# V products of the expert layers with V as the moving operand, sample tokens gathered by row

## The chip, the core and the metric

The kernel runs on one core of a Trainium2 chip. The metric is the device time of one launch in microseconds (us), lower is better. The kernel before takes 2223.47 us, the median of three runs.

## What is computed

A decoder step of two layers for 288 tokens: 256 prompt tokens and 32 sample tokens, 1024 features each, in float32. Each layer is a token mixer (layer 0 a recurrent block, layer 1 a convolution module) followed by a PEER layer, and the change lies in the PEER layers alone:

```python
q = (xt @ w_q).reshape(n_tok, 8, 2, 128)
s = einsum('thpc,hpkc->thpk', q, sub_keys)
sv, si = top_k(s, 16)
cand = sv[:, :, 0, :, None] + sv[:, :, 1, None, :]
best, pos = top_k(cand.reshape(n_tok, 8, 256), 16)
eidx = take_along_axis(cand_idx, pos)          # 128 of 16384 experts for each token
g = softmax(best)
act = gelu(einsum('ted,td->te', u_tab[eidx], x))
out = einsum('te,ted->td', g * act, v_tab[eidx])
```

Each token picks 8 x 16 experts. An expert has a row of 1024 numbers in `u_tab` and one in `v_tab`.

## The kernel before, in words

**Dense instead of gathered.** The kernel computes every expert for every token, and a gate that is zero for experts not picked takes the place of the gather. The 16384 experts lie in 128 tiles of 128. For a U tile TensorE makes the 128 x 288 block of `u . x`, ScalarE applies the gelu into `hidden[:, e, :]`, VectorE multiplies it by the gates, and the V products add `v^T . hidden` to the output.

**Slabs.** All weights come as one stream of 592 slabs of 128 x 1024 float32 (512 KB), 296 for each layer. SyncE loads slab n into one of two landing buffers (`land`, `LANDS = 2`, L401) as soon as the low part of slab n-2 has been taken. ScalarE rounds it to `w_hi` (`split`, L503), VectorE makes the rest `w_lo = land - w_hi` (L1328; for some slabs of the mixer GpSimd does, L456), and TensorE multiplies in three terms, hi.hi, lo.hi and hi.lo (`three_terms`, L784 to L786). `w_hi` and `w_lo` have four slots each, and ScalarE splits slab r+3 when TensorE is done with slab r-1. A slab is a U tile, or half of the output features (512) for two V tiles; so a layer has 128 U slabs and 128 V slabs, and each takes 24 products of 128 x 128 weights with 288 moving columns.

**Order of the slabs in a layer** (0 to 295): 0 to 39 the mixer and the queries; 40 to 129 U tiles 0 to 89; 130 to 167 V of tiles 0 to 37; 168 to 205 the other U tiles; 206 to 295 the other V slabs. `hidden` has 90 places, the last 38 U tiles take those that V has read. The output is summed over four passes (`PASSES`), each of 4 chunks of 128 features in PSUM banks 4 to 7, and `add_acc` (L1478) adds a pass to `x` at its end.

**Gates.** They are made by tokens, in three blocks of experts (38, 52 and 38 tiles) and 84 chunks of 12 or 8 tokens. For a chunk VectorE compares two index rows with an iota (`onehots`, L1450: a mask of tokens x tiles and one-hot rows of tokens x 128), multiplies the mask by three parts of the gate (L1455), TensorE multiplies one by the other in tiny bf16 products (`expand`, L844), and VectorE multiplies the result in PSUM into `hidden` (`apply`, L1467). A table, `ONEHOTS_AT`, says at which slab each chunk is made; it is expanded after the slab that follows and applied two slabs later. All gates of a block must be applied before its first V tile is rounded to `g_hi` (ScalarE, L703) and `g_lo` (VectorE, L1555).

**Program order on VectorE.** In the loop of slab r: apply, `g_lo` of slab r+1, `w_lo` of slab r+3, one-hots, sums. Nothing overtakes.

Of the kernel before, what the change touches and what calls it, by code (L numbers as in the profile page):

```python
# [37 lines left out]
HELD = 90  # L38
HS = 38
BLOCKS = ((0, HS), (HS, HELD), (HELD, HELD + HS))  # L40
# [19 lines left out]
def layer_slabs():  # L60

    slabs = [("IN", r, r - IN0) for r in range(IN_N)]
    slabs += [("OUT", r, r - OUT0) for r in range(OUT0, OUT0 + OUT_N)]
    slabs += [("Q", r, r - Q0) for r in range(Q0, Q0 + Q_N)]
    slabs += [("U", stream_u(e), e) for e in range(HELD)]
    parts = (("V", 0, 1, 0), ("V", 0, 0, 1), ("U", 2), ("V", 1, 0, 1), ("V", 1, 1, 2),
             ("V", 2, 1, 2), ("V", 2, 0, 3))
    for part in parts:
        lo, hi = BLOCKS[part[1]]
        if part[0] == "U":  # L70
            slabs += [("U", stream_u(e), e) for e in range(lo, hi)]
        else:
            slabs += [("V", stream_v(e, part[2]), e, part[3]) for e in range(lo, hi, 2)]
    return slabs


LAYER = layer_slabs()
SLABS = len(LAYER)
TOTAL = DEPTH * SLABS
PASSES = 4  # L80
PASS_HALF = (1, 0, 1, 0)
PASS_ENDS = [max(r for r, s in enumerate(LAYER) if s[0] == "V" and s[3] == p) for p in range(PASSES)]
PASS_STARTS = [min(r for r, s in enumerate(LAYER) if s[0] == "V" and s[3] == p) for p in range(PASSES)]
# [11 lines left out]
GTOK = (12, 8, 12)  # L95
GCH = [T // t for t in GTOK]
# [5 lines left out]
def gate_schedule():  # L102


    at = []
    for b in range(len(BLOCKS)):
        kind = [(s[0], s[2] // HELD * 2 + (s[2] % HELD >= HS)) if s[0] in "UV" else None for s in LAYER]
        made = max(r for r, k in enumerate(kind) if k == ("U", b))
        first = ROUTED if b == 0 else made + 1
        last = min(r for r, k in enumerate(kind) if k == ("V", b)) - 4  # L110
        if b == 1:
            first = min(r for r, k in enumerate(kind) if k == ("V", 0))
        room = [1.5 if LAYER[r][0] == "V" else 2.3 for r in range(first, last + 1)]
        total, done, r = sum(room), 0.0, first - 1
        for c in range(GCH[b]):
            while done <= total * c / GCH[b] and r < last:
                r += 1
                done += room[r - first]
            at.append(r)
    return at  # L120
# [9 lines left out]

X_OUT, X_ALL = 8, 8 + 4 * PASSES

# [35 lines left out]
def build(nc, x0, stream, cols_d, keys_d, blocks_d, cstate_d, y_d, h_d, rgc_d, cfp_d, cfs_d):  # L168
    with ExitStack() as ctx:
# [25 lines left out]
        rg_last = sb("rg_last", [P, CH, 1 + NSEQ, RG_W - 1])  # L195

# [23 lines left out]
        wide_w = view(flat, 60 * T, CH, SL, ZROW)  # L220
# [30 lines left out]
        sq = view(flat, SQ_SLOT * T, CH, T)  # L251
# [4 lines left out]
        diag = view(flat, CAND_SLOT * T, max(TAPS), P)  # L256
# [3 lines left out]
        cand = [view(flat, CAND_SLOT * T, h, TOPK * TOPK) for h in (HEADS, HEADS, 2)]  # L260
# [7 lines left out]
        picks_b = view(work_b, 2 * (E + 1024), 2, T)  # L268
        gate_terms = view(work_b, 2 * (E + 1312), TERMS, T)
# [36 lines left out]
        acc_done = sem("acc_done")  # L306
        x_in = [sem(f"x_in_{k}") for k in range(4)]
# [76 lines left out]
        def slots_of(r):  # L384

            e = LAYER[r][2] % HELD
            return slice(e, e + (1 if LAYER[r][0] == "U" else 2))

        def block_of(r):
            e = LAYER[r][2]  # L390
            return 2 * (e // HELD) + (e % HELD >= HS)


        @block.sync
        def _(sp):
            for n in range(TOTAL):
# [34 lines left out]
        def _(pool):  # L431
# [1248 lines left out]
```

## Time and profile before

| | us |
|---|---|
| three timed runs | 2220.68, 2223.47, 2223.64 |
| median | 2223.47 |
| span of the profiled execution, first to last instruction | 2219.5 |
| TensorE busy in it | 2176.6 (98%) |
| VectorE busy in it | 1713.3 (77%) |
| ScalarE busy in it | 1020.0 (46%) |
| GpSimd busy in it | 90.7 (4%) |

The profiled execution's own time is not listed apart from the three; its span is 4.0 us under their median. Matmuls are pipelined, so the distance from one start to the next tells what one costs, not its listed duration; on VectorE and ScalarE, too, a listed duration runs some 0.08 us into that of the next instruction. Times in the timeline are counted from the start of the span.

### The profile page before, as it was taken

The numbers are of one execution on the slowest core, as the hardware profiler recorded it, in microseconds if no ns is written. First come the engines' busy times: TensorE is split into PE (matmuls) and PEld (weight loads), VectorE is DVE, ScalarE is ACT, GpSimd is POOL, SyncE is SP. The second block draws the span as 40 slices with busy tenths as digits, with TensorE's granted clock in tenths as the row PEclk, the third lists the DMA queues.
The fourth block names the chain that finished last, engine by engine and source line by source line (L and its number), as shares of the span: only waits on it lengthen the run. The fifth ranks groups of instructions, "written<-read, shape, count | busy, mean of one in ns | idle before, by whom it ended". The sixth has DMA issues, their size and how long they took to land.

```text
span 2219.5 us, 47454 instructions
## 1 busy us (share of the span) xinstructions
PE 2176.6 (98%) x20042; PEld 2136.2 (96%) x20042; DVE 1713.3 (77%) x3335; ACT 1020.0 (46%) x1494; POOL 90.7 (4%) x53
## 2 busy tenths in 40 slices
PE   8999999999999999999999999999999999999998
PEld 7899999999999999999997999999999999999998
DVE  7888986667877688866699879976668777788765
ACT  5654453334443344445655544533344433444453
POOL 0023000000000000000100040000000000000000
PEclk9999999999999999999999999999999999999999
DMA  5344544444444444446421435444444444444453
GB/s 170 114 146 133 170 153 140 146 145 152 149 155 144 143 150 144 146 155 204 136 85 55 154 125 162 155 152 143 144 152 153 153 144 145 150 144 144 153 165 113
DMA packets 91458, 320.99 MB, mean 145 GB/s; under 512 B 12144, under 2 KB 14448, under 8 KB 90992
## 3 DMA queue, kind: packets, MB, share of 16 engines
q1 hardware_dynamic: 90672, 315.79, 44.0%
q8 instruction: 159, 2.61, 0.5%
q10 hardware_dynamic: 576, 2.18, 0.2%
q14 instruction: 51, 0.42, 0.1%
HBM read 315.50 MB, written 2.43 MB: 143 GB/s over the span
## 4 chain that ended last, share of the span: by engine, by line
PE 77%; DVE 13%; DMA 5%; ACT 3%; issue 2%; POOL 0%; SPq 0%; DVEq 0%; ACTq 0%
PE ps L784 24%; PE ps L786 23%; PE ps L785 23%; PE ps L844 6%; DMA land<-stream_dram 5%; DVE w_lo L1328 3%; ACT w_hi L503 2%; DVE work L1214 1%; DVE hidden L1214 1%; POOL w_lo L456 0%; DVE work L1222 0%; DVE hidden L1234 0%; PE ps L899 0%; DVE hidden L1362 0%; DVE rstd L1035 0%
## 5 line engine op out<-in xcount | busy, mean ns | idle before, releaser
L784 PE MATMUL ps<-act_hi,w_hi 128*128 128x288 f32 x2688 | 810.6, 302 | 17.9 <-DVE act_lo L1054 5.1
L1328 DVE TENSOR_TENSOR w_lo<-land,w_hi 128x1024 fp32r<-128x1024 f32 x562 | 686.5, 1222 | 167.5 <-ACT w_hi L503 163.1
L785 PE MATMUL ps<-act_hi,w_lo 128*128 128x288 f32 x2688 | 794.6, 296 | 0.0
L786 PE MATMUL ps<-act_lo,w_hi 128*128 128x288 f32 x2688 | 792.3, 295 | 0.0
L503 ACT CAST w_hi<-land 128x1024 fp32r<-128x1024 f32 x592 | 618.0, 1044 | 188.7 <-DMA land<-stream_dram 170.5
L784 PE MATMUL ps<-g_hi,w_hi 128*128 128x288 f32 x2048 | 610.0, 298 | 0.5 <-DVE x L1478 0.5
L785 PE MATMUL ps<-g_hi,w_lo 128*128 128x288 f32 x2048 | 603.6, 295 | 0.0
L786 PE MATMUL ps<-g_lo,w_hi 128*128 128x288 f32 x2048 | 603.5, 295 | 0.0
L784 PEld LDWEIGHTS ps<-act_hi,w_hi 128*128 128x128 f32 x2688 | 505.2, 188 | 26.0 <-issue 12.6
L786 PEld LDWEIGHTS ps<-act_lo,w_hi 128*128 128x128 f32 x2688 | 507.4, 189 | 0.0
L785 PEld LDWEIGHTS ps<-act_hi,w_lo 128*128 128x128 f32 x2688 | 506.3, 188 | 0.8
L784 PEld LDWEIGHTS ps<-g_hi,w_hi 128*128 128x128 f32 x2048 | 384.3, 188 | 1.0 <-DVE w_lo L1328 0.9
L785 PEld LDWEIGHTS ps<-g_hi,w_lo 128*128 128x128 f32 x2048 | 384.4, 188 | 0.1
L786 PEld LDWEIGHTS ps<-g_lo,w_hi 128*128 128x128 f32 x2048 | 384.4, 188 | 0.0
L703 ACT CAST g_hi<-hidden 128x576 fp32r<-128x576 f32 x256 | 172.5, 674 | 441.1 <-PE ps L786 441.1
L738 ACT ACTIVATE hidden<-ps 128x288 f32<-128x288 f32 x256 | 105.0, 410 | 433.1 <-PE ps L786 432.9
L1555 DVE TENSOR_TENSOR g_lo<-hidden,g_hi 128x576 fp32r<-128x576 f32 x256 | 193.1, 754 | 103.1 <-ACT g_hi L703 103.1
L1467 DVE TENSOR_TENSOR hidden<-ps,hidden 128x456 f32<-128x456 f32 (+1 forms) x168 | 103.1, 614 | 175.8 <-PE ps L844 175.8
L1450 DVE TENSOR_TENSOR work<-work 128x456 bf16<-128x456 bf16 (+1 forms) x336 | 190.4, 608 | 0.0
L1455 DVE TENSOR_TENSOR work<-work 128x456 bf16<-128x456 bf16 (+1 forms) x504 | 163.5, 379 | 0.0
L844 PE MATMUL ps<-work 128*128 128x38 bf16 (+1 forms) x5184 | 160.5, 183 | 0.0
L844 PEld LDWEIGHTS ps<-work 128*128 128x128 bf16 x5184 | 143.0, 97 | 12.2
(180 smaller groups left out, 1013.3 us busy)
## 6 DMA issues: line engine op xcount, KB each, us to landing
land<-stream_dram SPq DMA_DIRECT2D x592, 512.0 KB, 3.3
x<-x_dram SPq DMA_DIRECT2D x4, 288.0 KB, 5.9
y_t_dram<-hidden SPq DMA_DIRECT2D x8, 144.0 KB, 1.9
work<-keys_dram SPq DMA_DIRECT2D x1, 1024.0 KB, 7.8
work<-keys_dram ACTq DMA_DIRECT2D x1, 1024.0 KB, 5.5
work<-cstate_dram ACTq DMA_DIRECT2D x1, 960.0 KB, 8.1
cfs_t_dram<-hidden SPq DMA_DIRECT2D x8, 120.0 KB, 3.5
work<-blocks_dram SPq DMA_DIRECT2D x4, 128.0 KB, 5.7
```

The costliest lines, as they stand in the source:

```text
L503: nc.scalar.copy(w_hi[:, m, :], land[:, n % LANDS, :]).then_inc(w_hi_ready, 1)
L703: nc.scalar.copy(g_hi[:, ring:ring + 2, :], hidden[:, slots_of(r + 1), :]).then_inc(g_hi_ready, 1)
L738: nc.scalar.activation(hidden[:, e % HELD, :], ps[:, LIN + U_INDEX[r] % 2, 0:T], ACT.Gelu_apprx_tanh).then_inc(evacuated[U_INDEX[r] % 2], 1)
L784: nc.tensor.matmul(out, w_hi[:, slot, wsl], hi, start=start, stop=False)
L785: nc.tensor.matmul(out, w_lo[:, slot, wsl], hi, start=False, stop=False)
L786: return nc.tensor.matmul(out, w_hi[:, slot, wsl], lo, start=False, stop=stop)
L844: mm = nc.tensor.matmul(ps[:, GBANK + g % 2, t * n:(t + 1) * n], of_token(j, t), of_token(terms[k], t), start=(k == 0), stop=(k == TERMS - 1))
L1328: V.tensor_tensor(w_lo[:, k, :], land[:, n % LANDS, :], w_hi[:, k, :].bitcast(F32), ALU.subtract).then_inc(lo_by_dve, 1)
L1450: did(V.tensor_tensor(out, keys_of.unsqueeze(1).to_broadcast(shape), per_token(picks_b[:, kind, tok], shape), ALU.is_equal))
L1455: ins = V.tensor_tensor(terms[k], mask, per_token(gate_terms[:, k, tok], shape), ALU.mult)
L1467: V.tensor_tensor(tok, ps[:, GBANK + g % 2, 0:GTOK[b] * (hi - lo)].rearrange("p (t i) -> p i t", t=GTOK[b]), tok, ALU.mult).then_inc(gated, 1)
L1555: V.tensor_tensor(g_lo[:, ring:ring + 2, :], hidden[:, slots_of(r + 1), :], g_hi[:, ring:ring + 2, :].bitcast(F32), ALU.subtract).then_inc ...
```

## The change

**V token-major.** `three_terms` stays for U, but `v_slab` now takes 128 experts x 128 prompt tokens of `g_hi` or `g_lo` as weights and lets 512 columns of V move: 12 products of 512 columns a slab, for two token halves. The output lies as 256 tokens x 1024 features in PSUM banks 4 to 7 for the whole layer (one pass). Both halves of a pair of tiles follow each other (a visit of two slabs), so `g_hi` and `g_lo` are made once for two slabs; the last seven pairs come half by half (slabs 282 to 288, then 289 to 295). `turn_back` copies the sums to SBUF (`y_tok`), transposes them by TensorE and adds them to `x`.

**Sample tokens.** `hidden` and the gates hold 256 tokens; the 32 sample tokens leave the dense V path. ScalarE writes their gelu values to a ring (`smp_stage`), SyncE stores them in DRAM (64 KB for four U tiles). VectorE computes addresses (`index_samples`), GpSimd issues indirect DMAs (`fetch_samples`): 32 that fetch one activation for each partition, then 64 that fetch 128 rows of 2 KB of V, into seven landing buffers. VectorE adds 32 times `row x (gate x activation)` to an accumulator (`add_sample`), at slabs 230 to 284, and eight small products (`sum_samples`) bring that into `x`'s layout.

**Order.** U tiles 0 to 95 at slabs 40 to 135, V of tiles 0 to 31 at 136 to 167, U tiles 96 to 127 at 168 to 199, the other V slabs at 200 to 295. Gates in two blocks of 64 tiles, 64 chunks of 8 tokens, made at slabs 101 to 132 and 200 to 229, one chunk a slab (two at 200 and at 215).

The core of the diff:

```diff
-HELD = 90
-BLOCKS = ((0, HS), (HS, HELD), (HELD, HELD + HS))
+HELD = 96
+BLOCKS = ((0, 64), (64, P))
+FIRST = 32
+TWICE = 7
...
+    for e in range(0, FIRST, 2):
+        visit(e, (1, 0))
+    slabs += [("U", stream_u(e), e) for e in range(HELD, P)]
+    for e in range(FIRST, P - 2 * TWICE, 2):
+        visit(e, (1, 0))
+    for half in (1, 0):
+        for e in range(P - 2 * TWICE, P, 2):
+            visit(e, (half,))
...
-GTOK = (12, 8, 12)
-GCH = [T // t for t in GTOK]
+GTOK = (8, 8)
+GCH = [TP // t for t in GTOK]
...
+                L, r = divmod(n - STORE_LAG, SLABS)
+                if r in U_INDEX and U_INDEX[r] % GROUP == GROUP - 1:
+                    e = U_INDEX[r] - GROUP + 1
+                    for k in range(2):
+                        sp.wait_ge(evacuated[k], L * USES + USE_U + U_INDEX[r] // 2 + 1)
+                    at = e % STAGE
+                    sp.dma_start(act_d[L][:, e:e + GROUP, :], smp_stage[:, at:at + GROUP, :]
+                                 ).then_inc(smp_stored[at // GROUP], 16)
...
+            def fetch_samples(L):
+                pool.wait_ge(smp_indexed, L + 1)
+                for k in range(RINGS):
+                    pool.wait_ge(smp_stored[k], 16 * (L + 1) * (P // STAGE))
+                acts = act_d[L].rearrange("j i (s one) -> (j i s) one", one=1)
+                for k in range(SMP):
+                    nc.gpsimd.indirect_dma_start(
+                        out=smp_act[:, k:k + 1], out_offset=None, in_=acts,
+                        in_offset=bass.IndirectOffsetOnAxis(ap=smp_idx[:, 2, k:k + 1], axis=0)).then_inc(smp_acts, 16)
+                rows = stream.rearrange("s p (two w) -> (s p two) w", two=2)
+                for k in range(SMP):
...
+                        pool.wait_ge(smp_added, L * SMP + k - SMP_LANDS + 1)
+                    for half in range(2):
+                        nc.gpsimd.indirect_dma_start(
+                            out=smp_land[buf][:, half * 512:half * 512 + 512], out_offset=None, in_=rows,
+                            in_offset=bass.IndirectOffsetOnAxis(ap=smp_idx[:, half, k:k + 1], axis=0)
+                        ).then_inc(smp_landed[buf], 16)
...
                 if n == POOL_END - 1:
+                    fetch_samples(0)
                     wide_weights()
+                if n == TOTAL - 1:
+                    fetch_samples(1)
...
-                        nc.scalar.activation(hidden[:, e % HELD, :], ps[:, LIN + U_INDEX[r] % 2, 0:T],
+                        nc.scalar.activation(hidden[:, e % HELD, :], ps[:, LIN + U_INDEX[r] % 2, 0:TP],
+                                             ACT.Gelu_apprx_tanh)
...
+                        nc.scalar.activation(smp_stage[:, e % STAGE, :], ps[:, LIN + U_INDEX[r] % 2, TP:T],
                                              ACT.Gelu_apprx_tanh).then_inc(evacuated[U_INDEX[r] % 2], 1)
...
+                def term(ii, tb):
+                    out, tok, row = ps[:, acc_bank(half, tb), :], slice(tb * P, tb * P + P), slice(ii * 512, ii * 512 + 512)
+                    nc.tensor.matmul(out, g_hi[:, ring + ii, tok], w_hi[:, m, row], start=first and ii == 0, stop=False)
+                    nc.tensor.matmul(out, g_hi[:, ring + ii, tok], w_lo[:, m, row], start=False, stop=False)
+                    return nc.tensor.matmul(out, g_lo[:, ring + ii, tok], w_hi[:, m, row], start=False,
+                                            stop=last and ii == 1)
...
+            def turn_back(L, half):
...
+                for c in range(4 * half, 4 * half + 4):
+                    for tb in range(2):
+                        mm = nc.tensor.transpose(turned(c)[:, tb * P:tb * P + P],
+                                                 y_tok[:, tb, c * P:c * P + P], ident[:, :])
+                    mm.then_inc(y_turned, 1)
...
+            def add_sample(L, k):
...
+                dve.wait_ge(smp_landed[k % SMP_LANDS], 32 * (L * len(range(k % SMP_LANDS, SMP, SMP_LANDS)) + k // SMP_LANDS + 1))
+                w = smp_act[:, k:k + 1]
...
+                    V.scalar_tensor_tensor(out=smp_acc, in0=smp_land[k % SMP_LANDS], scalar=w, in1=smp_acc,
+                                           op0=ALU.mult, op1=ALU.add).then_inc(smp_added, 1)
```

**How the instructions move.** VectorE, V slabs in which the last block's gates are made, two loops of the kernel before (the line 1555 row is `g_lo`, 1328 `w_lo`, 1450 and 1455 the one-hots, 1467 the apply):

```order
L1467 TENSOR_TENSOR hidden<-ps,hidden 128x38x12
L1555 TENSOR_TENSOR g_lo<-hidden,g_hi 128x576
L1328 TENSOR_TENSOR w_lo<-land,w_hi 128x1024
L1450 TENSOR_TENSOR work<-work 128x456
L1450 TENSOR_TENSOR work<-work 128x1536
L1455 TENSOR_TENSOR work<-work 128x456 x3
L1555 TENSOR_TENSOR g_lo<-hidden,g_hi 128x576
L1328 TENSOR_TENSOR w_lo<-land,w_hi 128x1024
```

and two loops of the changed kernel (1750 is `g_lo`, 1472 `w_lo`, 1594 and 1599 the one-hots, 1614 the apply):

```order
L1614 TENSOR_TENSOR hidden<-ps,hidden 128x32x8 x2
L1750 TENSOR_TENSOR g_lo<-hidden,g_hi 128x512
L1472 TENSOR_TENSOR w_lo<-land,w_hi 128x1024
L1594 TENSOR_TENSOR work<-work 128x512
L1594 TENSOR_TENSOR work<-work 128x1024
L1599 TENSOR_TENSOR work<-work 128x512 x3
L1614 TENSOR_TENSOR hidden<-ps,hidden 128x32x8 x2
L1472 TENSOR_TENSOR w_lo<-land,w_hi 128x1024
```

Before, two slabs share one chunk and each has a `g_lo`; now each slab has a chunk of its own, its apply is in two parts (the second block's tiles lie in two pieces of `hidden`), and two slabs share a `g_lo`.

VectorE again, the changed kernel at slabs 231 to 233, behind the last apply (1676 is the sum of `add_sample`):

```order
L1472 TENSOR_TENSOR w_lo<-land,w_hi 128x1024
L1676 SCALAR_TENSOR_TENSOR hidden<-hidden,smp_act 128x1024
L1472 TENSOR_TENSOR w_lo<-land,w_hi 128x1024
L1750 TENSOR_TENSOR g_lo<-hidden,g_hi 128x512
L1472 TENSOR_TENSOR w_lo<-land,w_hi 128x1024
L1676 SCALAR_TENSOR_TENSOR hidden<-hidden,smp_act 128x1024
```

The sums stand behind `w_lo` of their loop and ahead of the next loop's `g_lo` and `w_lo`. There was nothing in their place before.

GpSimd, from the first mixer to the middle of layer 1, before and now (456 and 535 make `w_lo` of mixer slabs, 514 and 526 are the indirect DMAs):

```order
L456 TENSOR_TENSOR w_lo<-land,w_hi 128x1024 x14
L446 MEMSET hidden 128x1088
L450 COPY hidden<-cols 128x8x31 x4
L456 TENSOR_TENSOR w_lo<-land,w_hi 128x1024 x3
L463 COPY hidden<-hidden 128x240 x8
```

```order
L535 TENSOR_TENSOR w_lo<-land,w_hi 128x1024 x14
L514 DMA smp_act<-act_d,smp_idx 128x1 x32
L526 DMA hidden<-stream_dram,smp_idx 128x512 x64
L501 MEMSET hidden 128x1088
L505 COPY hidden<-cols 128x8x31 x4
L535 TENSOR_TENSOR w_lo<-land,w_hi 128x1024 x3
L545 COPY hidden<-hidden 128x240 x8
```

The 96 indirect DMAs of layer 0 stand ahead of the memset and copies of the convolution's wide weights and of `w_lo` of the next layer's first three slabs.

## Rows read from the trace of the kernel before

**Rows 1.** The page's first part: engine, busy us, share of the span, instructions.

```profile
PE 2176.6 (98%) x20042; PEld 2136.2 (96%) x20042; DVE 1713.3 (77%) x3335; ACT 1020.0 (46%) x1494; POOL 90.7 (4%) x53
```

**Rows 2.** Windows of layer 0: slabs 77 to 295, and 206 to 254.

```profile
core 0: us, PE busy (x) PEld busy (x) DVE busy (x) ACT busy (x) POOL busy (x), PEclk, DMA share, GB/s
313.66:1088.78 775.12, 774.88 (x7859) 768.15 (x7858) 569.53 (x869) 334.74 (x445) 12.21 (x8) 1.00 0.47 152
775.93:955.94 180.01, 180.01 (x2042) 178.29 (x2041) 155.46 (x247) 79.94 (x99) 0.00 (x0) 1.00 0.45 144
```

**Rows 3.** Timeline of PE: first products of slabs 204, 205 (U), 261, 262 (V).

```profile
769.53 0.30 PE L784 MATMUL ps<-act_hi,w_hi 128*128 128x288 f32 x1
...
772.73 0.30 PE L784 MATMUL ps<-act_hi,w_hi 128*128 128x288 f32 x1
...
975.02 0.29 PE L784 MATMUL ps<-g_hi,w_hi 128*128 128x288 f32 x1
...
978.21 0.29 PE L784 MATMUL ps<-g_hi,w_hi 128*128 128x288 f32 x1
```

**Rows 4.** Timeline of PE: one expansion of 52 columns, and what follows.

```profile
722.17 0.80 PE L844 MATMUL ps<-work 128*128 128x52 bf16 x24
722.81 0.38 PE L784 MATMUL ps<-act_hi,w_hi 128*128 128x288 f32 x1
```

**Rows 5.** Timeline of DVE: apply and comparisons of 416; a chunk of 456, `g_lo`.

```profile
755.83 0.58 DVE L1467 TENSOR_TENSOR hidden<-ps,hidden 128x416 f32<-128x416 f32 x1
...
761.21 0.97 DVE L1450 TENSOR_TENSOR work<-work 128x416 bf16<-128x416 bf16 x2
...
779.22 1.26 DVE L1450 TENSOR_TENSOR work<-work 128x456 bf16<-128x456 bf16 x2
780.40 1.00 DVE L1455 TENSOR_TENSOR work<-work 128x456 bf16<-128x456 bf16 x3
781.32 0.75 DVE L1555 TENSOR_TENSOR g_lo<-hidden,g_hi 128x576 fp32r<-128x576 f32 x1
781.98 1.22 DVE L1328 TENSOR_TENSOR w_lo<-land,w_hi 128x1024 fp32r<-128x1024 f32 x1
```

**Rows 6.** DMA issues: KB each, median us to landing.

```profile
land<-stream_dram SPq DMA_DIRECT2D x592, 512.0 KB, 3.3
...
work<-keys_dram ACTq DMA_DIRECT2D x1, 1024.0 KB, 5.5
work<-cstate_dram ACTq DMA_DIRECT2D x1, 960.0 KB, 8.1
```

**Rows 7.** Timeline of ACT: casts of slabs 280, 284 to 287.

```profile
1026.70 1.05 ACT L503 CAST w_hi<-land 128x1024 fp32r<-128x1024 f32 x1
...
1041.14 1.05 ACT L503 CAST w_hi<-land 128x1024 fp32r<-128x1024 f32 x1 [1.14 <-DMA land<-stream_dram]
...
1043.80 1.05 ACT L503 CAST w_hi<-land 128x1024 fp32r<-128x1024 f32 x1 [0.61 <-DMA land<-stream_dram]
...
1046.94 1.05 ACT L503 CAST w_hi<-land 128x1024 fp32r<-128x1024 f32 x1 [0.57 <-DMA land<-stream_dram]
...
1049.56 1.05 ACT L503 CAST w_hi<-land 128x1024 fp32r<-128x1024 f32 x1
```

**Rows 8.** Timeline of POOL: copies in V slabs; low part of a mixer slab.

```profile
966.78 4.32 POOL L450 COPY hidden<-cols 128x248 f32<-128x248 f32 x4
...
1086.96 2.41 POOL L456 TENSOR_TENSOR w_lo<-land,w_hi 128x1024 fp32r<-128x1024 f32 x1 [2.21 <-ACT w_hi L503]
```

**Rows 9.** Timeline of DVE: beside those of Rows 8, and one not.

```profile
970.53 1.66 DVE L1328 TENSOR_TENSOR w_lo<-land,w_hi 128x1024 fp32r<-128x1024 f32 x1
...
1087.75 1.94 DVE L1040 SCALAR_TENSOR_TENSOR act_lo<-x,cols,act_hi 128x288 fp32r<-128x288 f32 x1
...
1089.97 0.50 DVE L1040 SCALAR_TENSOR_TENSOR act_lo<-x,cols,act_hi 128x288 fp32r<-128x288 f32 x1
```

**Rows 10.** Timeline of PE: three transposes of 128 x 128.

```profile
305.28 0.49 PE L915 MATMUL ps<-ident,hidden 128*128 128x128 f32 x3
```

More of the change, by code:

```diff
@@ L105, in gate_schedule @@
     at = []
+    made = [max(U_AT[e] for e in range(lo, hi)) for lo, hi in BLOCKS]
+    first = (made[0] - 2, made[1] + 1)
+    last = (BLOCK_START[0] - 3, BLOCK_START[1] - 3)
     for b in range(len(BLOCKS)):
[L107 to L114, printed above, removed]
+        room = [1.2 if LAYER[r][0] == "V" else 2.0 for r in range(first[b], last[b] + 1)]
+        total, done, r = sum(room), 0.0, first[b] - 1
         for c in range(GCH[b]):
-            while done <= total * c / GCH[b] and r < last:
+            while done <= total * c / GCH[b] and r < last[b]:
                 r += 1
-                done += room[r - first]
+                done += room[r - first[b]]
             at.append(r)
@@ L386, in slots_of, with acc_bank, turned @@
             e = LAYER[r][2] % HELD
[L387 to L391, printed above, removed]
+            return slice(e, e + 2)
+        def acc_bank(half, tb):
+            return ACC + 2 * half + tb
+        def turned(c):
+            bank, at = (3, 7, ACC, ACC + 1, LIN, LIN, LIN + 1, LIN + 1)[c], c % 2 * TP
+            return ps[:, bank, at:at + TP]
         @block.sync
@@ L804, in v_slab @@
             def v_slab(L, r):
-                n, p, v = L * SLABS + r, LAYER[r][3], V_INDEX[r]
-                first, last = r == PASS_STARTS[p], r == PASS_ENDS[p]
+                n, half, v = L * SLABS + r, LAYER[r][3], max(k for k, q in enumerate(VISITS) if q <= r)
+                first, last = r == HALF_START[half], r == HALF_END[half]
                 ring, m = 2 * (v % 2), n % SLOTS
@@ L810, in v_slab @@
                 pe.wait_ge(ready, at)
[L811 to L825 removed]
+                pe.wait_ge(g_lo_ready, len(VISITS) * L + v + 1)
@@ L1015, in _ @@
             layer(1)
+            turn_back(1, 0)
             late_sum(SUM_FINAL, False)
@@ new lines, in apply, with add_late @@
+                for at, end in ((lo, min(hi, HELD)), (HELD, hi)):
+                    if at < end:
+                        tok = hidden[:, at % HELD:at % HELD + end - at, c * GTOK[b]:(c + 1) * GTOK[b]]
+                        ins = V.tensor_tensor(tok, got[:, at - lo:end - lo, :], tok, ALU.mult)
+                ins.then_inc(gated, 1)
+            def add_late(L, half):
+                if half == 0:
+                    dve.wait_ge(slab_used, SLABS * L + HALF_END[0] + 1)
+                    V.tensor_copy(y_tok[:, 1, 0:512], ps[:, acc_bank(0, 1), :]).then_inc(y_copied, 1)
+                for c in range(4 * half, 4 * half + 4):
+                    dve.wait_ge(y_turned, CH * L + ((c | 1) - 4 if half else c + 4) + 1)
+                    V.tensor_tensor(x[:, c, 0:TP], turned(c), x[:, c, 0:TP], ALU.add).then_inc(x_updated, 1)
+                    if L == 0 and half == 0:
@@ L1529, in peer @@
                 settle()
-                for kind in range(3):
-                    did(V.transpose(picks[:, kind, TP:T], picks_smp[:, kind, :]))
+                index_samples(L)
                 next_lo()
```

287 lines of the change are left out of this document (204 added, 83 removed).

## The prediction

> **What bounds the kernel now.** The page's first part comes first: TensorE is busy 98% of the span, no other engine over 77% [rows 1]. The windows of a PEER layer say the same from its first gate chunk (slab 77) to its end: 775.1 us, TensorE busy 774.9, granted clock 1.00, VectorE 569.5, DMA engines 0.47 [rows 2]. So I price slabs by the distance of starts on TensorE: 3.20 us for a U slab, 3.19 for a V slab, 133 ns for each of 24 products [rows 3]; an expansion of 24 products of 52 columns comes on top with 0.64 us [rows 4].
>
> What would come next if TensorE had less to do? Near the end of layer 0 two large transfers push the stream back, ScalarE waits for landings, and the loading ring shows its own pace: casts of slabs 284 and 286 are 5.80 us apart, of 285 and 287 5.76 [rows 7]. That is one landing buffer's cycle: landing 3.3 us [rows 6], cast 1.05 [rows 7], `w_lo` 1.22 [rows 5], and hand-overs. Two buffers: **one slab each 2.89 us at best**. The ring is hidden today, by only 0.3 us a slab.
>
> VectorE's prices, by starts [rows 5]: three comparisons or multiplications of 456 take 0.92 us (0.31 each); the pair of 456 and 1536 1.18; the pair of 416 and 1024 0.89 (its listing less the usual overlap of 0.08); an apply of 416 0.50; a `g_lo` of 576 0.66; `w_lo` 1.14. By width, 512 comes to 0.34 for a bf16 pass, 0.60 for an apply, 0.59 for `g_lo`; 1024 one-hots to 0.60.
>
> **The change, part by part** (one layer, from slab 77; both layers take the same).
>
> *U slabs without a chunk.* 59 of them (77 to 100, 133 to 135, 168 to 199) at 3.20: 188.8 us. The second, small gelu on ScalarE and SyncE's stores of 64 KB lie beside them: ScalarE is busy 335 of 775 us, the DMA engines have half their time [rows 2]. SyncE's wait ahead of a store is for a slab three behind TensorE, so the loads queued behind it aren't held. `index_samples` is some twenty tiny VectorE instructions; 24 slabs without gates follow it, in which VectorE needs 1.14 of 3.20, and that cover is enough for several us.
>
> *U slabs with a chunk*, 32 of them. TensorE: 3.20 and 24 products of 64 columns, between 0.64 [rows 4] and 0.79 by columns; I take 0.70, so 3.90. VectorE: `w_lo` 1.14, four passes of 512 at 0.34, 0.60, apply 0.60, together 3.70, just hidden. 32 x 3.90 = 124.8.
>
> *V slabs, the products.* 12 products of 512 columns: at least 12 x 133 ns = 1.60 us (if width cost nothing), at most 12 x 133 x 512/288 = 2.84 (if columns alone count). I take the upper, since the row is of a product of many columns. Either is under the ring's 2.89. So the V products save 0.30 us a slab, not 0.35 to 1.6: **the ring becomes the bound.** 46 slabs have neither chunk nor sum (136 to 167, 282 to 295): 132.9.
>
> *V slabs with a chunk*, 32 (200 to 231). VectorE: `w_lo` 1.14, half a `g_lo` 0.30, the chunk 1.96, and the apply in two parts of 256 columns, 0.33 each: 4.06 us. TensorE needs at most 2.84 + 0.70, the ring 2.89. So **VectorE sets the pace here**, slower than the 180.0/49 = 3.67 us a slab of the like stretch today [rows 2]: 129.9. What VectorE waits for (expansions) was ready a loop before.
>
> *V slabs with sums*, 50 (232 to 281), at the ring's 2.89: 144.5. A sum of 1024 columns costs about a `w_lo`, 1.14; one comes for 1.7 slabs, so VectorE has 1.14 + 0.30 + 0.67 = 2.1 of 2.89: hidden if its rows are there.
>
> *The transfers of the gather.* They bring 512 KB for each sum. The price nearest at hand: keys and state, 1984 KB [rows 6], made four slabs take 14.44 us [rows 7] instead of 11.56, 1.5 us per MB; so at most 0.75 us a sum, 24 us; at least 0. Those came as one block; the gather comes in pieces of 256 KB among engines half idle, and I take 0.4 of it: 9.6.
>
> *GpSimd beside VectorE.* A `w_lo` beside GpSimd's copies took 1.66 us instead of 1.22, and a small VectorE instruction beside its subtraction 1.94 instead of 0.50 [rows 8, 9]. The latter reads two whole tiles, an indirect DMA one column of offsets. 46 of the 96 indirect DMAs fall where VectorE is the bound: 0 to 46 x 0.44 = 20 us; I take 0.1 each, nearer nothing: 4.6.
>
> *GpSimd itself.* No indirect DMA of its is in this trace: between nothing and 2.41 us, its longest instruction [rows 8]. The chain starts when the last gelu values are stored (about slab 203) and must end by slab 284: 29 x 4.06 + 52 x 3.0 = 274, less some 7 us for store and landing, 267. 96 x 2.41 = 231. At both ends it is in time, so 0. VectorE's new wait for the rows has the next `g_lo` and `w_lo` queued behind it, and TensorE has w slots for three slabs only; GpSimd's own waits delay the wide weights and three `w_lo` of the next mixer, which have 10 slabs left.
>
> *Ends.* The late column sums (1.0), transposes of the first half (8 x 0.16 [rows 10]) and handing over gates and banks: 4. The second half's copy, transposes and adds come behind the last product; in layer 0 the next mixer's first products cover them (1 us left), at the very end nothing does (2).
>
> Sum: 188.8 + 124.8 + 132.9 + 129.9 + 144.5 + 9.6 + 4.6 + 4 = 739.1 against 775.1: 36 us a layer. Twice that, less 3: 69 us. 2219.5 - 69 = 2150.5; the median stands 4.0 over the span, so **2154 us**.
>
> **Rivals.**
>
> *A. GpSimd can't deliver (slower).* The sums wait when 96 indirect DMAs take over 267 us, 2.8 us each. If each costs 2.41 and also waits for one VectorE instruction such as `w_lo` (1.14), it is 3.55: 341 us, 74 late in each layer, all of it VectorE waiting with `w_lo` behind it: 2154 + 148 = **2302**. It is slower than before from 3.2 us each. For it: VectorE is busy all of slabs 200 to 231, and the two engines do hold each other up [rows 9]. Against: a transfer's issue touches little data. The Trainium skill ("SBUF — State Buffer", section "SBUF: two separate sides") says that a DMA issued from GpSimd finds no descriptors while VectorE holds the port pair that both share, and that the loser blocks for the whole instruction; the trace agrees as far as the blocking goes (1.94 us) [rows 9], no row here shows it for a DMA.
>
> *B. Contention at its upper ends.* Gather transfers at 24 and collisions at 20 us, instead of 9.6 and 4.6: 30 us more a layer, **2214**. For it: 512 KB each 2.89 us and as much again for each 1.7 slabs is twice the traffic of today.
>
> *C. V slabs at a product's own pace.* If the ring's cycle shortens with less in its way and a product costs clearly under its share of columns, say 2.6 us a slab: 96 x 0.29 + 9.6 = 37 us a layer, **2080**. Against: the cycle was measured with nothing else in its way [rows 7]. The Trainium skill ("TensorE: Matmul & The Clock Gate", section "Back-to-back issue gap") gives columns/2.4 + 2.5 ns, which would be 216 ns for 512 columns, 2.59 a slab. For 288 it gives 122.5 where starts are 133 apart [rows 3], so the trace doesn't agree; and by that rule alone, with the ring at 2.89, the sum stays.
>
> **How the numbers follow.** The forecast has 0.65 (its own range 2128 to 2185: 0.1 us on each V slab of the ring's pace is 19 us in all, and the prices between their bounds do the rest), A 0.14, B 0.13, C 0.05, the rest 0.03. 2100 to 2215 leaves out A and most of C. Differences under 0.2% (4.4 us) can't be told from no change. Faster is the forecast, C and nearly all of B: 0.82; same 0.03, where A is mild; slower 0.15.
>
> **What would show it.** Right: V slabs without gates or sums 2.8 to 3.0 us apart, ScalarE's casts there waiting for DMA landings, VectorE over 95% busy at slabs 200 to 231 and 4.0 to 4.2 us a slab, U slabs with a chunk 3.9. Wrong: VectorE waiting for sample rows (A), landings of the stream well over 3.3 us at slabs 230 to 284 or `w_lo` much over 1.22 (B), V slabs under 2.8 (C), or U slabs with a chunk over 4, which would put VectorE in charge there, too.

## The result, and the profile after

The changed kernel takes 2206.07 us (median of four runs, 2200.54 to 2208.9) where the kernel before takes 2222.07 beside it (four runs): a ratio of 0.9923, 95% interval 0.9906 to 0.994. It is faster, by 16 us (0.8%), where 69 were forecast. The profiled execution's span is 2203.2 us, 16.3 under that of before.

The page's first part, after [rows 1]:

```profile
PE 2069.7 (94%) x14922; PEld 1868.4 (85%) x14922; DVE 1612.5 (73%) x3132; ACT 967.5 (44%) x1642; POOL 454.9 (21%) x245
```

TensorE lost 107 us of work, but is busy only 94% of the span instead of 98%: most of what was saved turned into waiting. The windows of the PEER layers say where. The first row is layer 0 from slab 77 to 295 [rows 2]; then layer 0's U slabs with a chunk (101 to 132), V slabs without gates or sums (136 to 167), V slabs with a chunk (200 to 231), V slabs with sums (232 to 281), and slab 238 alone, with 1.5 us of the wait ahead of it; then layer 1's V slabs with a chunk and with sums.

```profile
core 0: us, PE busy (x) PEld busy (x) DVE busy (x) ACT busy (x) POOL busy (x), PEclk, DMA share, GB/s
314.26:1080.10 765.84, 719.69 (x5291) 632.48 (x5290) 517.86 (x751) 305.06 (x481) 193.16 (x104) 0.98 0.55 178
391.06:519.16 128.10, 127.69 (x1514) 125.25 (x1513) 120.33 (x222) 45.89 (x99) 0.00 (x0) 1.00 0.43 139
529.65:619.49 89.84, 89.09 (x387) 71.29 (x385) 47.19 (x47) 41.19 (x49) 0.00 (x0) 1.00 0.57 182
721.88:863.31 141.43, 121.14 (x1154) 93.55 (x1153) 129.55 (x274) 42.26 (x51) 112.41 (x38) 0.97 0.40 129
863.31:1036.41 173.10, 148.85 (x601) 117.20 (x601) 111.02 (x105) 65.42 (x76) 74.53 (x63) 0.93 0.77 252
883.20:889.95 6.75, 5.25 (x12) 4.12 (x13) 2.60 (x4) 2.15 (x3) 5.10 (x5) 0.50 0.93 337
1837.96:1979.39 141.43, 121.09 (x1154) 93.56 (x1153) 129.54 (x274) 42.24 (x51) 112.57 (x38) 0.97 0.41 129
1979.39:2146.22 166.83, 147.14 (x601) 115.86 (x601) 110.94 (x105) 65.46 (x76) 69.05 (x58) 0.95 0.78 250
```

Against the terms of the forecast, with the stretches taken from the starts of first products on TensorE:

| term, one layer | forecast | layer 0 | layer 1 |
|---|---|---|---|
| 59 U slabs without a chunk | 188.8 | 189.7 | 189.7 |
| 32 U slabs with a chunk | 124.8 | 128.1 | 128.1 |
| 46 V slabs without chunk or sum, and the ends | 132.9 + 4 | 133.5 | 133.3 |
| 32 V slabs with a chunk, and collisions | 129.9 + 4.6 | 141.4 | 141.4 |
| 50 V slabs with sums, and the gather's transfers | 144.5 + 9.6 | 173.1 | 166.8 |
| sum | 739.1 | 765.8 | 759.3 |

So the U slabs and the plain V slabs came within 3.6 us of the forecast, and two stretches did not. In the one with chunks the pace itself is right: most slabs follow each other by 3.72 and 4.36 us in turn, 4.04 on average. What is added stands at its end. The timeline of the changed kernel there, all engines, products and DMAs between left out:

```profile
848.71 0.74 DVE L1614 TENSOR_TENSOR hidden<-ps,hidden 128x256 f32<-128x256 f32 x2
849.38 1.20 DVE L1472 TENSOR_TENSOR w_lo<-land,w_hi 128x1024 fp32r<-128x1024 f32 x1
849.57 0.48 PE L911 MATMUL ps<-w_hi,g_hi 128*128 128x512 f32 x1
...
855.46 0.94 POOL L526 DMA_INDIRECT hidden<-stream_dram,smp_idx  x1 [0.30 <-issue]
856.57 0.19 DVE L1668 TENSOR_TENSOR smp_act<-smp_act,smp_gate 128x32 f32<-128x32 f32 x1 [5.99 <-DMA smp_act<-act_d,smp_idx]
...
860.32 0.75 DVE L1673 TENSOR_SCALAR hidden<-hidden,smp_act 128x1024 f32<-128x1024 f32 x1 [3.56 <-DMA hidden<-stream_dram,smp_idx]
860.99 0.75 DVE L1614 TENSOR_TENSOR hidden<-ps,hidden 128x256 f32<-128x256 f32 x2
...
862.48 0.69 DVE L1750 TENSOR_TENSOR g_lo<-hidden,g_hi 128x512 fp32r<-128x512 f32 x1 [0.74 <-ACT g_hi L785]
...
863.31 0.77 PE L911 MATMUL ps<-w_hi,g_hi 128*128 128x512 f32 x1 [10.76 <-DVE g_lo L1750]
```

VectorE reaches the first sum and waits 5.99 us for the activations and 3.56 us for the first sample rows. Queued behind it are the last chunk's apply and the next `g_lo`, and TensorE stands idle for 10.76 us. The same wait is in layer 1 (13.74 us from the first product of slab 231 to that of 232 in both layers). GpSimd was late with them, because 32 activation DMAs stand ahead of the first row DMA and it got one through for each slab. The timeline of GpSimd and VectorE, slabs with a chunk:

```profile
766.45 3.43 POOL L514 DMA_INDIRECT smp_act<-act_d,smp_idx  x1 [0.30 <-issue]
...
770.19 4.04 POOL L514 DMA_INDIRECT smp_act<-act_d,smp_idx  x1 [0.31 <-issue]
770.25 1.22 DVE L1472 TENSOR_TENSOR w_lo<-land,w_hi 128x1024 fp32r<-128x1024 f32 x1
771.38 1.02 DVE L1594 TENSOR_TENSOR work<-work 128x512 bf16<-128x512 bf16 x2
772.32 1.09 DVE L1599 TENSOR_TENSOR work<-work 128x512 bf16<-128x512 bf16 x3
773.33 0.75 DVE L1614 TENSOR_TENSOR hidden<-ps,hidden 128x256 f32<-128x256 f32 x2
```

Most of these DMA issues last 3.43 or 4.04 us and end 0.9 us after VectorE has come to its apply, the one pass that reads PSUM: 770.19 + 4.04 = 774.23, against 773.33. With VectorE waiting, the same issue takes 0.94.

In the stretch with sums TensorE waits in many places, and ScalarE's casts wait for landings. The changed kernel's DMA issues, first for slabs 136 to 167, then for slabs 232 to 281 (KB each, median us to landing):

```profile
land<-stream_dram SPq DMA_DIRECT2D x32, 512.0 KB, 3.3
...
land<-stream_dram SPq DMA_DIRECT2D x50, 512.0 KB, 4.2
...
hidden<-stream_dram,smp_idx POOLq DMA_INDIRECT x58, 4.9
```

With the gather beside it, a slab lands in 4.2 us instead of 3.3 [rows 6].

### The profile page after: what moved, and what is told of

The parts are those of the page before. It is cut to its first block, busy times and chain, and to the rows that moved or that the text cites. A ratio compares the mean times of both kernels' runs of the same rounds, so it can differ in the third digit from the quotient of the medians.

```text
span 2203.2 us, 37386 instructions
## 1 busy us (share of the span) xinstructions
PE 2069.7 (94%) x14922; PEld 1868.4 (85%) x14922; DVE 1612.5 (73%) x3132; ACT 967.5 (44%) x1642; POOL 454.9 (21%) x245
## 4 chain that ended last, share of the span: by engine, by line
PE 47%; DVE 17%; DMA 16%; POOL 10%; ACT 6%; issue 4%; SPq 0%; DVEq 0%; ACTq 0%; POOLq 0%
DMA land<-stream_dram 15%; PE ps L880 12%; PE ps L882 12%; PE ps L881 12%; POOL smp_act L514 10%; DVE w_lo L1472 7%; ACT w_hi L585 5%; PE ps L911 3%; PE ps L912 3%; PE ps L913 2%; PE ps L958 2%; DVE work L1358 1%; DVE hidden L1358 1%; PE ps L1039 0%; DVE hidden L1676 0%
## 5 line engine op out<-in xcount | busy, mean ns | idle before, releaser
L911 PE MATMUL ps<-w_hi,g_hi 128*128 128x512 f32 x1024 | 416.6, 407 | 79.0 <-DVE g_lo L1750 78.5
L514 POOL DMA_INDIRECT smp_act<-act_d,smp_idx x64 | 212.7, 3323 | 1101.7 <-DMA act_d<-smp_stage 1082.8
L912 PE MATMUL ps<-w_lo,g_hi 128*128 128x512 f32 x1024 | 404.8, 395 | 0.0
L913 PE MATMUL ps<-w_hi,g_lo 128*128 128x512 f32 x1024 | 404.7, 395 | 0.0
L911 PEld LDWEIGHTS ps<-w_hi,g_hi 128*128 128x128 f32 x1024 | 195.8, 191 | 141.5 <-issue 87.9
L913 PEld LDWEIGHTS ps<-w_hi,g_lo 128*128 128x128 f32 x1024 | 195.7, 191 | 43.1
L912 PEld LDWEIGHTS ps<-w_lo,g_hi 128*128 128x128 f32 x1024 | 196.3, 192 | 37.3
L526 POOL DMA_INDIRECT hidden<-stream_dram,smp_idx x128 | 151.1, 1180 | 155.0 <-DVE hidden L1676 128.2
L1599 DVE TENSOR_TENSOR work<-work 128x512 bf16<-128x512 bf16 x384 | 138.9, 414 | 0.0
L1594 DVE TENSOR_TENSOR work<-work 128x512 bf16<-128x512 bf16 (+1 forms) x256 | 130.1, 548 | 0.0
```

The costliest lines, as they stand in the source:

```text
L514: nc.gpsimd.indirect_dma_start(out=smp_act[:, k:k + 1], out_offset=None, in_=acts, in_offset=bass.IndirectOffsetOnAxis(ap=smp_idx[:, 2, k: ...
L526: nc.gpsimd.indirect_dma_start(out=smp_land[buf][:, half * 512:half * 512 + 512], out_offset=None, in_=rows, in_offset=bass.IndirectOffset ...
L911: nc.tensor.matmul(out, g_hi[:, ring + ii, tok], w_hi[:, m, row], start=first and ii == 0, stop=False)
L912: nc.tensor.matmul(out, g_hi[:, ring + ii, tok], w_lo[:, m, row], start=False, stop=False)
L913: return nc.tensor.matmul(out, g_lo[:, ring + ii, tok], w_hi[:, m, row], start=False, stop=last and ii == 1)
L1599: ins = V.tensor_tensor(terms[k], mask, per_token(gate_terms[:, k, tok], shape), ALU.mult)
```

## The experiments

**Theory 1:** the loss is a late first sum (GpSimd's order) and then the gather's traffic, which stretches the stream's landings. **Theory 2:** it is the traffic alone; the stall only gave it time, and would come back elsewhere. **Theory 3:** VectorE's sums hold up the low parts of the slabs.

### Without the samples

```diff
-                    fetch_samples(0)
...
-                    fetch_samples(1)
...
-                V.scalar_tensor_tensor(out=smp_acc, in0=smp_land[k % SMP_LANDS], scalar=w, in1=smp_acc,
+                V.scalar_tensor_tensor(out=smp_acc[:, 0:1], in0=smp_land[k % SMP_LANDS][:, 0:1], scalar=w, in1=smp_acc[:, 0:1],
```

> Left out: all 96 indirect DMAs of each layer, and the sums are shrunk from 1024 columns to one; the sample tokens' outputs miss their PEER part. This is the price of everything that the sample tokens cost on GpSimd, the DMA engines and VectorE at slabs 230 to 284. Theory 1 (a late first sum, then gather traffic): the 10.8 us stall of TensorE before slab 232 goes, and slabs 232 to 281 go at 2.8 us instead of 3.4, so 37 to 43 us a layer: 2122 to 2135 us. Theory 2 (traffic alone) and theory 3 (the sums on VectorE) give the same here. If the V slabs with sums stay over 3.1 us apart, all three are wrong and the V products themselves or the loading ring are slower there.

Measured: 2131.27 us (2128.57 to 2133.37), 0.9595 of before [0.9579, 0.9611]. The windows of slabs 200 to 231 and 232 to 281, layer 0:

```profile
719.35:850.63 131.28, 121.99 (x1155) 94.59 (x1153) 128.90 (x274) 42.23 (x50) 0.00 (x0) 0.99 0.39 129
850.63:996.71 146.08, 140.94 (x601) 113.80 (x602) 81.28 (x105) 65.46 (x76) 5.58 (x5) 0.98 0.57 194
```

The stall and 27 us of the sums' stretch are gone. Nearly all that went wrong belongs to the sample path, 75 us: the forecast without its terms for transfers and collisions, 2154 - 2 x 14.2 = 2126, is within 6 us of this.

### The sums alone

As above, but with the sums at their full 1024 columns.

> Left out: all 96 indirect DMAs; the sums keep their 1024 columns and add what lies in the landing places, weighted by the gates, so the sample tokens' outputs are not the reference's. Theories 1 and 2: the sums lie beside the products, within 6 us of the kernel without samples. Theory 3 (VectorE's sums hold up the low parts of the slabs): at least 20 us slower than that kernel.

Measured: 2131.49 us (2128.86 to 2133.2), 0.9596 [0.958, 0.9612]. The group of the sums in it (line, count, busy and mean ns, idle before):

```profile
L1671 DVE SCALAR_TENSOR_TENSOR hidden<-hidden,smp_act 128x1024 f32<-128x1024 f32 x62 | 80.1, 1291 | 0.0
```

80 us of VectorE's work cost 0.2 us where no DMA runs beside them: theory 3 falls there.

### The fetch alone

All DMAs and waits stay, the sums are cut to one column as in the first diff.

> Left out: of each sum 1023 of its 1024 columns; all DMAs and waits stay. Theories 1 and 2: within 10 us of the changed kernel (2196 to 2210), with the 10.8 us stall before slab 232 still there. Theory 3: near the kernel without samples but for the stall, about 2150.

Measured: 2196.61 us (2194.28 to 2197.88), 0.9888 [0.9871, 0.9904]. What TensorE and VectorE wait for in it (us in total, times, longest):

```profile
PE ps L911 <- DVE g_lo L1750: 73.6, 58, 10.3
...
DVE smp_act L1668 <- DMA smp_act<-act_d,smp_idx: 12.1, 2, 6.1
...
DVE hidden L1673 <- DMA hidden<-stream_dram,smp_idx: 6.9, 2, 3.6
```

The waits of the changed kernel are all there without the sums' work. It is 9.5 us faster than the changed kernel, but the sums' stretches gave only 1.6 and 1.4 of that (173.1 to 171.5, 166.8 to 165.4). More of it lies in slabs 40 to 76 (129.1 to 128.0 and 130.5 to 127.7), where no sum runs and where the kernels with two landing buffers range from 127.7 to 130.6 anyway. So the sums cost some 3 us even beside the gather.

### Activations in groups

```diff
-                for k in range(SMP):
-                    nc.gpsimd.indirect_dma_start(
-                        out=smp_act[:, k:k + 1], out_offset=None, in_=acts,
...
+                for k in range(8):
+                    fetch_act(k)
+                for k in range(SMP):
+                    if k == 5:
+                        for j in range(8, 16):
+                            fetch_act(j)
+                    fetch_rows(k)
+                    if 6 <= k < 22:
+                        fetch_act(k + 10)
...
-                if k == 0:
-                    dve.wait_ge(smp_acts, 16 * SMP * (L + 1))
+                if k % 8 == 0:
+                    dve.wait_ge(smp_acts[k // 8], 16 * 8 * (L + 1))
```

> The whole computation; GpSimd issues 8 activation DMAs, then the rows of sums 0 to 4, 8 more, rows 5 and 6, and from there one activation DMA beside each pair of row DMAs, instead of 32 activation DMAs ahead of the first row. Theory 1: GpSimd gets one DMA through for each slab at slabs 204 to 231, so 8 and 10 are issued by slab 222; the stall of 10.8 us in each layer goes, and with it the pile of 14 row DMAs in the stretch after it (5 to 8 us a layer): 2168 to 2178 us. Theory 2 (the traffic costs the same wherever it starts, and the stall only gave it time): 2190 to 2206.

Measured: 2179.64 us (2176.2 to 2181.43), 0.9809 [0.9792, 0.9825]. The windows of slabs 200 to 231 and 232 to 281 of layer 0, and 232 to 281 of layer 1:

```profile
719.88:851.71 131.83, 121.23 (x1155) 93.54 (x1153) 129.45 (x274) 42.24 (x50) 96.52 (x28) 1.00 0.47 149
851.71:1022.66 170.95, 144.09 (x601) 113.63 (x601) 112.41 (x108) 65.54 (x76) 83.02 (x74) 0.97 0.76 247
1955.37:2119.97 164.60, 145.42 (x601) 114.61 (x601) 110.68 (x108) 65.58 (x76) 78.28 (x69) 0.97 0.76 244
```

The stall is gone, the slabs with a chunk take 9.6 us less in layer 0 (141.4 to 131.8), and it did not come back elsewhere: theory 2 falls in its pure form, though the time is 1.6 us above theory 1's range. But the sums' stretch gave back only 2 us in each layer (173.1 to 171.0, 166.8 to 164.6), not 5 to 8: the pile of row DMAs behind the stall was not what stretched it. 48 us of the samples' price are left, 25 and 23 of them in the sums' stretches (171.0 against 146.1 without samples in layer 0, 164.6 against 141.8 in layer 1). The next runs ask whether they are traffic.

### Bytes or pieces

Of the grouped kernel, rows of 1 KB instead of 2 KB in the first, and one row DMA instead of two for a sum in the second:

```diff
-                rows = stream.rearrange("s p (two w) -> (s p two) w", two=2)
+                rows = stream.rearrange("s p (four w) -> (s p four) w", four=4)
...
-                            out=smp_land[buf][:, half * 512:half * 512 + 512], out_offset=None, in_=rows,
+                            out=smp_land[buf][:, half * 512:half * 512 + 256], out_offset=None, in_=rows,
```

> The kernel with activation DMAs in groups, and each row DMA brings 1 KB for each partition instead of 2 KB, as many DMAs and rows as before: half the bytes of the gather, other rows than those wanted. What is left between the grouped kernel and the one without samples is 2179.6 - 2131.3 = 48 us, by theory 1 the gather's traffic against the stream. If its bytes are what costs: 48 / 2 less, 2150 to 2162. If the number of DMAs or of rows costs: 2174 to 2184.

```diff
-                    for half in range(2):
+                    for half in range(1):
```

> The kernel with activation DMAs in groups, and of each sample's row only the first 512 of 1024 features are fetched (one row DMA for a sum instead of two, each with all its bytes); the other half of each sum adds what lies there. Bytes and number are both halved: 2150 to 2162 by either. Beside the run with half rows it tells bytes from number: both alike means bytes.

Measured: 2153.54 us (2152.69 to 2157.45), 0.9697 [0.9681, 0.9713], with half rows; 2160.15 us (2150.66 to 2161.16), 0.9709 [0.9685, 0.9734], with one half. With half the bytes 26 and 19 of the 48 us go, about half, and half as many DMAs did no better than as many as before: it is the bytes.

### Three landing buffers

```diff
-LANDS = 2
+LANDS = 3
...
-STAGE, GROUP = 16, 4
+STAGE, GROUP = 8, 4
...
-STORE_LAG = 8
+STORE_LAG = 7
```

> The kernel with activation DMAs in groups, and three landing buffers for the stream instead of two (room for the third from a ring of 8 instead of 16 tiles of sample activations). Theory 1a (a landing that the gather stretches passes straight to TensorE, because two buffers leave the ring no slack): most of the 48 us goes, and plain V slabs come at TensorE's own 2.72 us: 2133 to 2150. Theory 1b (the DMA engines have no more to give while 82 slabs' worth of bytes moves in the time of 50): the same within 12 us, 2168 to 2182.

Measured: 2100.35 us (2098.54 to 2102.58), 0.9452 [0.9436, 0.9467]; with the whole computation it is the fastest of all kernels here. Windows of slabs 136 to 167, 200 to 231 and 232 to 281 of layer 0, and 232 to 281 of layer 1:

```profile
522.69:609.78 87.09, 87.09 (x387) 72.08 (x385) 48.44 (x48) 41.73 (x49) 0.00 (x0) 1.00 0.60 194
712.17:844.00 131.83, 121.25 (x1155) 93.56 (x1153) 129.45 (x274) 42.22 (x51) 96.15 (x28) 1.00 0.47 149
844.00:983.97 139.97, 136.76 (x601) 112.45 (x601) 112.61 (x108) 65.56 (x76) 88.39 (x74) 1.00 0.88 304
1907.33:2043.47 136.14, 136.14 (x601) 112.62 (x601) 111.76 (x108) 65.58 (x76) 78.48 (x69) 1.00 0.87 297
```

The same bytes go through in 136 to 140 us instead of 165 to 171, at 304 GB/s instead of 247. With two buffers the DMA engines were not at their end; a stretched landing just had nowhere to hide. Theory 1b falls. The gain, 79 us, is above what was expected, 33 of it beyond the lower end of the range: the sums' stretches gave 31 and 28, above the 24 each that the samples had left, since the third buffer also lifts the ring's own pace (2.72 us a V slab, 87.09/32), and slabs 40 to 76 gave 3.9 and 5.5 (127.7 to 123.8, 129.3 to 123.8). The smaller ring of sample activations came with the third buffer in all three kernels and was not tried alone; the U slabs behind slab 76, which fill it, keep their pace (189.7 and 128.1 us a layer with either).

The other two kernels with three buffers:

> The changed kernel with its own order on GpSimd (32 activation DMAs first) and three landing buffers. With groups and three buffers it was 2100.4. If the late first sum and the loading ring are separate prices: the stall of 10.8 us before slab 232 is back in each layer, the 14 row DMAs that follow at once are hidden by the third buffer, 2118 to 2128. If the third buffer also gave the stall back: about 2100. If the pile of row DMAs still reaches TensorE: over 2130.

Measured: 2111.36 us (2109.5 to 2112.58), 0.9499 [0.9481, 0.9518], under the range. In layer 0 the stall is there (8.2 us of TensorE's waiting, its longest), in layer 1 it is not, and the reason is GpSimd. The timeline of GpSimd and VectorE in this kernel, from places of layer 0, then of layer 1, where activation DMAs are issued:

```profile
717.97 3.90 POOL L514 DMA_INDIRECT smp_act<-act_d,smp_idx  x1 [522.75 <-DMA act_d<-smp_stage]
...
722.14 1.21 DVE L1472 TENSOR_TENSOR w_lo<-land,w_hi 128x1024 fp32r<-128x1024 f32 x1
722.17 3.94 POOL L514 DMA_INDIRECT smp_act<-act_d,smp_idx  x1 [0.30 <-issue]
...
785.69 1.21 DVE L1472 TENSOR_TENSOR w_lo<-land,w_hi 128x1024 fp32r<-128x1024 f32 x1
786.21 3.46 POOL L514 DMA_INDIRECT smp_act<-act_d,smp_idx  x1 [0.30 <-issue]
...
1791.44 2.91 POOL L514 DMA_INDIRECT smp_act<-act_d,smp_idx  x1 [523.64 <-DMA act_d<-smp_stage]
...
1794.66 0.95 POOL L514 DMA_INDIRECT smp_act<-act_d,smp_idx  x1 [0.30 <-issue]
1794.72 1.22 DVE L1472 TENSOR_TENSOR w_lo<-land,w_hi 128x1024 fp32r<-128x1024 f32 x1
...
1795.91 1.18 POOL L514 DMA_INDIRECT smp_act<-act_d,smp_idx  x1 [0.31 <-issue]
...
1797.40 0.96 POOL L514 DMA_INDIRECT smp_act<-act_d,smp_idx  x1 [0.30 <-issue]
...
1807.15 1.21 DVE L1472 TENSOR_TENSOR w_lo<-land,w_hi 128x1024 fp32r<-128x1024 f32 x1
1807.68 1.51 POOL L514 DMA_INDIRECT smp_act<-act_d,smp_idx  x1 [0.30 <-issue]
```

In layer 1 all 32 go through 1.45 us apart on average (1791.44 to 1836.38) beside the same passes of VectorE, and the first rows are in time. The issues at 786.21 and 1807.68 began alike, 0.52 us behind the start of a `w_lo`. The first was held over that `w_lo` and the five bf16 passes behind it, and ended 0.9 us after the start of the apply (788.77); the second ended 0.9 us after the end of that one `w_lo` (1808.29).

> Left out: all 96 indirect DMAs of each layer, and the sums are shrunk to one column, as in the kernel without samples; with three landing buffers. It prices the sample tokens once the ring has slack: with two buffers and grouped activations they cost 2179.6 - 2131.3 = 48 us. If the third buffer hides the gather wholly, this is within 6 us of the grouped kernel with three buffers: 2094 to 2101. If the gather still takes time from the stream there: 2070 to 2090.

Measured: 2097.02 us (2095.84 to 2097.65), 0.9427 [0.9411, 0.9443]. With three buffers and grouped activations the samples cost 3.3 us by the medians, 5.6 by the ratios to the kernel before, where they cost 48 with two buffers. The third buffer takes off 34 us without samples, too (2131.3 to 2097.0): that part of its gain has nothing to do with the gather.

| median us | two landing buffers | three |
|---|---|---|
| activations first (the change) | 2206.1 | 2111.4 |
| activations in groups | 2179.6 | 2100.4 |
| without samples | 2131.3 | 2097.0 |

### What holds an indirect DMA on GpSimd

```diff
+                few = 1 if b else GTOK[b] // 2
-                shape = [P, GTOK[b] // 2, hi - lo, 2]
+                shape = [P, few, hi - lo, 2]
...
-                    ins = V.tensor_tensor(terms[k], mask, per_token(gate_terms[:, k, tok], shape), ALU.mult)
+                    ins = V.tensor_tensor(terms[k][:, 0:few], mask[:, 0:few], per_token(gate_terms[:, k, tok], shape), ALU.mult)
```

> The changed kernel, with the bf16 passes of the second block's chunks (comparisons and multiplications) cut to 2 of 8 tokens each, so that those gates are wrong. It asks what holds an activation DMA on GpSimd for 3.3 us where others take 0.95. Theory G (GpSimd gets one through only where VectorE is not in a pass from SBUF to SBUF): the 32 activation DMAs of a layer take under 2 us each, the first rows are issued before slab 225 and no sum is waited for; VectorE no longer sets the pace at slabs 200 to 231, which go at TensorE's 3.5 us: about 2145 us. Theory H (an activation DMA is slow by itself, for its 128 pieces of 4 bytes): they stay at 3 us or more.

Measured: 2141.36 us (one run). GpSimd's groups (count, busy and mean ns, idle before), first that of the activation DMAs in the changed kernel, then two of this run:

```profile
L514 POOL DMA_INDIRECT smp_act<-act_d,smp_idx x64 | 212.7, 3323 | 1101.7 <-DMA act_d<-smp_stage 1082.8
...
L526 POOL DMA_INDIRECT hidden<-stream_dram,smp_idx x128 | 152.2, 1189 | 241.2 <-DVE hidden L1677 159.2 <-DVE g_lo L1751 55.9 <-issue 21.9
...
L514 POOL DMA_INDIRECT smp_act<-act_d,smp_idx x64 | 71.4, 1115 | 1092.5 <-DMA act_d<-smp_stage 1073.6 <-issue 18.9
```

An activation DMA falls from 3323 ns on average to 1115, as much as one of rows: theory H falls. Theory G holds in that VectorE's long chain of passes is what delays the issue: shorter passes were the only edit. As a rule ("only where VectorE is not in such a pass") it falls by layer 1 of the run above.

## Why the prediction was wrong, point by point

**The bound: right.** Plain V slabs come 2.81 us apart (89.84/32) against 2.89, and ScalarE's casts there wait for landings. With three landing buffers they come at 2.72, TensorE's own pace, so the ring did bound them, by 0.09 us a slab. The forecast of 36 us a layer failed in two steps, the time of GpSimd's first deadline and the price of the gather's transfers; smaller terms follow behind them.

**"GpSimd itself ... in time, so 0": wrong, 10.8 us in each layer.** The step that failed took one price for all 96 DMAs, at most 2.41 us, and held their sum against the last deadline, slab 284. There are two prices: beside the chunks 3.95 us from one to the next (29 starts from 739.45 to 849.91), above the upper bound, and 1.25 to 2.3 us behind them. So the sum is in time, and the first deadline is not: the first sum stands at slab 230 with 34 DMAs ahead of it, most of them at the high price. By the forecast's own pace they had 27 x 4.06 less 7 us for store and landing, 103 us, 3.0 for each. Rival A had the mechanism (GpSimd held up by VectorE, with `w_lo` behind the wait), but charged it to the whole chain, and priced the hold at one `w_lo`, 1.14; in the timeline above it is `w_lo` and five bf16 passes, 3.1 us. Its 74 us a layer did not come, since VectorE is not packed from slab 232 on. Activations in groups took off 26 us.

On the mechanism, the prediction weighed a sentence of the Trainium skill ("SBUF — State Buffer", section "SBUF: two separate sides"): GpSimd can't write a DMA's descriptors while VectorE holds the shared ports. The Trainium skill says this of a VectorE operation in a 2-port mode, a condition that the prediction left out; the same section of the Trainium skill says that `tensor_tensor` has no 2-port mode and, with both inputs in SBUF, contends with GpSimd's reads. The trace agrees with the blocking, not with that condition: the passes that hold an issue here are all `tensor_tensor`. They are as long with the DMAs as without (0.41 us listed for 512 columns in bf16 in both), and GpSimd alone waits, mostly 3.43 to 4.04 us against 0.94. Whether it is the reading of the offsets that is held up, no run shows. A hold of one instruction fits layer 1 of the run with three buffers and activations first, where all activation DMAs but the first took 0.94 to 1.83 us beside the same passes; it does not account for the hold over six passes in a row in the changed kernel.

**"GpSimd beside VectorE", 4.6: it came to nothing.** VectorE keeps its pace of 4.04, 0.02 under the forecast; the price was on the other engine.

**"The transfers of the gather", 9.6 of at most 24: mis-sized.** They cost 48 us in both layers together, 24 each, its upper bound. This is the larger of the two misses: 2 x 14.4 of the 52.7 us that are missing in all. The bound came from rows in which the ring set the pace [rows 7], and "pieces among engines half idle" was no reason for 0.4 of it. The engines do have time to spare, but the ring has none to wait with: it is the bound already, so each us by which a landing is late comes off TensorE, shared between two buffers. With the landing of 4.2 us that the trace shows, the prediction's cycle of 5.78 us becomes 6.68, 3.34 us a slab, 167 us for 50 slabs; measured are 166.8 in layer 1, and 173.1 in layer 0, where keys and state land as well. Part of that agreement is luck: the cycle that was measured without the gather is 5.62 (2 x 2.81), and from it the same sum gives 163. The prediction had the cycle and both of its terms, and priced the traffic apart from them.

**U slabs with a chunk**, 3.90: 4.00. TensorE's expansion takes 0.80, the upper end; VectorE's 120.3 of 128.1 us are hidden, so at 4.00 it is still TensorE that is in charge there.

**The ends.** Forecast 3 us outside the two stretches of layers; measured 8.8: the span less both sums is 2203.2 - 765.8 - 759.3 = 678.1, before 2219.5 - 2 x 775.1 = 669.3. Of it the first 16 slabs of layer 1 take 4.4 (125.1 to 129.5) and what lies behind the last product 2.6. Which wait it is in the mixer was not tried.

Together: 26.7 and 20.2 in the layers and 5.8 at the ends, 52.7 us of a forecast gain of 69. Rival B's number, 2214, is the nearest; its transfers were right, its collisions were not, so that it comes so near is partly luck: 20 us of collisions stand where the stall of 10.8 and smaller misses were.

## What to carry to other kernels

A queue that is in time for its last consumer can be late for its first: price each deadline with what stands ahead of it. Where a loading ring sets the pace, traffic is not hidden by idle DMA engines; recompute the ring's cycle with the longer landing, and see what one more buffer gives (here 79 us with the groups, 95 without). Whether a third buffer would have helped the kernel before was not tried; in the stretch of [rows 2] TensorE leaves it nothing to give, busy 774.9 of 775.1 us.

## What had not been expected of the hardware

- An indirect DMA of 128 rows costs GpSimd 0.95 us and 0.30 to the next, for 4 bytes a row as for 2 KB. Beside VectorE's chains of bf16 passes it is mostly held over the whole chain, 3.4 to 4.0 us, but in some stretches only to the end of the pass that runs (0.94 to 1.83 us). In one profile, of three buffers with the activations first, both states stand, the first in nearly all of layer 0's activation DMAs, the second in nearly all of layer 1's. Where in a pass the issue begins does not decide it: of two that began 0.52 us into a `w_lo`, one took 3.46 us and one 1.51. What does is open.
- Products of 512 columns start 227 ns apart (2.72/12). With 133 ns for 288 [rows 3] that is (227 - 133) / 224 = 0.42 ns a column and some 12 ns for each product, so a wide product costs a little less than its columns at the price of the narrow one (227 against 236 ns).
- Stalls cost more than their length: TensorE's granted clock is 0.93 and 0.95 in the sums' stretches, 1.00 with three buffers. Slab 238, behind a wait, ran at 0.50, the lower of the two levels (1.2 GHz), and its twelve products started over 4.82 us instead of 2.50 (11 x 227 ns).
